# Projection tiles between SSD steps, and norms inside other stages, in a two-block kernel

### Which function is being tuned?

```python
h = rmsnorm_2(x, norm_mix_w[l])
u = h @ w_in[l]
u_ssd, u_mla = jnp.split(u, [IN_SSD], axis=-1)
# ssd_mixer(u_ssd)
z, xbc, dt = jnp.split(u, [SSD_D_INNER, SSD_D_INNER + SSD_XBC], axis=-1)
xbc = jax.nn.silu(causal_depthwise_conv(xbc, conv_w, conv_b))
dt = jax.nn.softplus(dt + dt_bias)
a_cum = jnp.cumsum(a_dt, axis=-1)
decay_in = segsum_exp(a_cum)
cb = jnp.einsum("bclgn,bcsgn->bcgls", cm, bm)
y_diag = jnp.einsum("bcgls,bgecls,bcsgep->bclgep", cb, decay_in, x_dt)
states = jnp.einsum("bclgn,bgecl,bclgep->bcgepn", bm, decay_states, x_dt)
_, prev = lax.scan(step, h0, ...)
y_off = jnp.einsum("bclgn,bcgepn,bgecl->bclgep", cm, prev, jnp.exp(a_cum))
y = (y_diag + y_off + xs * d_skip) * jax.nn.silu(z)
y = rmsnorm_2(y by group, norm_w)
# mla_mixer(u_mla)
q_lat, kv_lat, k_rope = jnp.split(u, [MLA_Q_RANK, MLA_Q_RANK + MLA_KV_RANK], axis=-1)
q = rmsnorm_2(q_lat, q_norm_w) @ w_q_up
kv = rmsnorm_2(kv_lat, kv_norm_w) @ w_kv_up
p = jax.nn.softmax(masked scores)
# and then
x = x + jnp.concatenate([y_ssd, y_mla], axis=-1) @ w_out[l]
x = x + memory_attention(rmsnorm_2(x, norm_memx_w[l]), rmsnorm_2(mem, norm_mem_w[l]), ...)
```

### What was edited?

The columns of the projection are reordered: xbc, with dt after its first half, then the latents, then z. The grid runs the first 16 tiles, with the dt chain between them; 24 more steps (three tiles) run before SSD, and the last 11 tiles run as `fill_pe` inside the 16 SSD steps. z is written raw, its silu comes at step 14, and it is multiplied in after the last step. The decays use one PSUM bank and three bf16 parts of the running sums in place of f32. Squares of the latents, of the gated groups and of the memory are made by GpSimd; the latents are normed within SSD, the groups within the attention at units 24 to 41.

```diff
+W2_ORDER = list(range(8, 16)) + [29, 16, 20, 17, 21, 18, 22, 19, 23] + list(range(24, 29)) + list(range(8))
+W2_CONV = [m for m in W2_ORDER if 8 <= m < 24]
...
+        FILLS = [[3, 3, 2] if n % 4 == 0 else [0 if n > 13 else 6 if n < 8 else 5] for n in range(16)]
+        FILLS[6], FILLS[7] = [8], [4]
...
+        GROUPS = (29, 33, 37, 41)
+        gsq = lambda g: zt(30 + g)
+        norm_t = lambda j: rs[:, 0:SEQ] if j else spare
+        FILL_SPLITS = (1, 2, 6, 12, 14, 15)
...
-            gemm_grid(L, cnt, 8, 30, n2, SEQ, src="hn", halved=True, head="post")
...
+            def after_tile(m):
+
+                if m == 11:
...
+                if m == 13:
+                    L.take("dtk", 2)
...
+            gemm_grid(L, cnt, 8, 16, n2, SEQ, src="hn", halved=True, head="post", after=after_tile)
+
+            fill = {"p": 16, "k": 0}
+
+            def fill_pe(steps):
+
+                for _ in range(steps):
+                    p, k = fill["p"], fill["k"]
+                    if k == 0:
+                        if p % 4 == 0:
+                            fill["slab"] = slab_in(L, cnt)
+                        fill["b"] = acc_open(L, cnt)
+                    w = slab_view(fill["slab"], 8, min(4, 30 - 4 * (p // 4)) * P)
+                    mm = mm_split(L, fill["b"], [x[:, k, (p % 4) * P:(p % 4 + 1) * P] for x in w], n2(k), SEQ,
+                                  k == 0, k == 7)
+                    if k == 7:
+                        L.put(mm, "acc_full")
+                        if p % 4 == 3 or p == 29:
+                            freed[fill["slab"]] = ("acc_full", L.made["acc_full"])
+                    fill["p"], fill["k"] = p + (k == 7), (k + 1) % 8
+            fill_pe(24)
...
+                pick = C("pick_b").bitcast(BF16)
                 for e in range(4):
                     hd = 4 * g + e
-                    mm = pe.matmul(ps[:, r, e * P:(e + 1) * P], ident[0:16, hd:hd + 1].to_broadcast([16, P]),
-                                   cumT[0:16, c, :], start=False, stop=e == 3)
+                    mm = pe.matmul(ps[:, 1, e * P:(e + 1) * P], pick[0:96, hd:hd + 1].to_broadcast([96, P]),
+                                   cum_b[0:96, c, :], start=False, stop=e == 3)
                 L.put(mm, "pd")
...
+            for n in range(16):
+                c, g = divmod(n, 4)
                 s0 = c * P
-                for q in range(2):
-                    if c or q:
-                        L.take("xdt")
-                    for j in range(4):
-                        mm = pe.transpose(ps[:, 4, j * P:(j + 1) * P], zt(8 + 4 * q + j)[:, s0:s0 + P], ident)
-                    L.put(mm, "px")
+                ssd_decays(n)
...
+                fill_pe(FILLS[n][-1])
+                if n == 5:
...
+                if n == 6:
...
-            for g in range(4):
-                rms_pe(L, cnt, 2, SEQ)
-
-            rms_pe(L, cnt, 3, SEQ)
-            rms_pe(L, cnt, 2, SEQ)
...
+                if n == 24:
+                    L.take("acc4", 5)
+                    b = acc_open(L, cnt)
+                    for g in range(4):
+                        for j in range(4):
+                            mm = pe.matmul(ps[:, b, 4 * g + j:4 * g + j + 1], gsq(g)[:, j * P:(j + 1) * P],
+                                           ones[:, 0:1], start=True, stop=True)
+                    L.put(mm, "acc_full")
...
+                if n in GROUPS:
+                    g = GROUPS.index(n)
+                    if g == 0:
+                        L.take("rinv")
+                    st_open(L, cnt)
+                    for j in range(4):
+                        mm = pe.matmul(ps[:, 5, j * P:(j + 1) * P],
+                                       root16[:, 4 * g + j:4 * g + j + 1].to_broadcast([P, P]), ident,
+                                       start=True, stop=True)
+                    L.put(mm, "st_full")
...
+            def mem_norm(m0):
+
+                if m0 == 0:
+                    L.take("acc4")
+                    for j in range(2):
+                        mm = pe.matmul(sums(MEM, j), zt(34)[:, j * P:(j + 1) * P], ones[:, 0:1], start=True, stop=True)
+                    L.put(mm, "sum4")
+                elif m0 == 2:
+                    spread_pe(L, cnt, MEM)
...
-            gemm_deep(L, cnt, 16, 16, 2, lambda k: zt(k), SEQ, tail="late", mid=lambda: rms_pe(L, cnt, DT, MEM))
+            gemm_deep(L, cnt, 16, 16, 2, lambda k: zt(k), SEQ, tail="late", mid=mem_norm)
...
+                if n == 14:
+                    for m in range(8):
+                        L.fin(act.activation(zt(m), zt(m), ACT.Silu), "win")
+                if n in FILL_SPLITS:
+                    split_hi_part(L, cnt)
...
+                if n == 7:
+                    L.take("root")
+                    for j in range(3):
+                        norm_in(24 + j, V("mla_q_norm_w_2", j), rs[:, 0:SEQ], "lat")
+                if n == 9:
+                    L.take("root")
+                    for j in range(2):
+                        norm_in(27 + j, V("mla_kv_norm_w_2", j), r_kv, "lat")
...
+            y_out(3, 0)
+            y_out(3, 1)
+            dve.wait_ge(sem("win"), 38)
+            for m in range(8):
+                L.fin(tt(zt(m), zt(m), zt(8 + m), ALU.mult), "gated")
...
+                if n in GROUPS:
+                    g = GROUPS.index(n)
+                    L.take("st_full")
+                    for j in range(2):
+                        ins = stt_(norm_t(j), zt(2 * g + j), V("ssd_norm_w_2", 2 * g + j), ps[:, 5, :], ALU.mult, ALU.mult)
+                        L.fin(ins, "st_free") if j else L.step(ins)
+                    for j in range(2):
+                        split_dve(L, norm_t(j), zt(2 * g + j), "mix2")
...
+            def squares_pool(acc, temp, tiles_of):
+
+                for i, x in enumerate(tiles_of):
+                    ins = pool.tensor_tensor(temp if i else acc, x, x, ALU.mult)
+                    if i:
+                        L.step(ins)
+                        ins = pool.tensor_tensor(acc, acc, temp, ALU.add)
+                    if i < len(tiles_of) - 1:
+                        L.step(ins)
...
+                if 2 <= hd < 6:
+                    L.take("gated", 2)
+                    squares_pool(gsq(hd - 2), sc[:, 1, 0:SEQ], [zt(2 * (hd - 2) + j) for j in range(2)])
+            pool.wait_ge(sem("in_m"), 16)
+            squares_pool(zt(34)[:, 0:MEM], zt(34)[:, MEM:2 * MEM], [memt[:, j, :] for j in range(DT)])
```

More of the change, by code:

```diff
@@ L64, in slab_plan @@
     deep("mlp_w2_1", 32, 8, 16, 2)
-    grid("w_in_2", 8, tiles(24) + [(3088 + x * P, P) for x in range(5)] + [(3072, 16, 3728, 32)], 4)
+    w2 = tiles(24) + [(3088 + x * P, P) for x in range(5)] + [(3072, 16, 3728, 32)]
+    grid("w_in_2", 8, [w2[m] for m in W2_ORDER], 4)
     for half in range(2):
@@ L327, in build @@
         pair_full = []
+        FILLS = [[3, 3, 2] if n % 4 == 0 else [0 if n > 13 else 6 if n < 8 else 5] for n in range(16)]
+        FILLS[6], FILLS[7] = [8], [4]
+        filled = []
+        at = 0
+        for steps in FILLS:
+            filled.append([])
+            for k in steps:
+                filled[-1].append([p for p in range(19, 30) if at < 8 * (p - 18) <= at + k])
+                at += k
+        assert at == 88, at
+        GROUPS = (29, 33, 37, 41)
+        gsq = lambda g: zt(30 + g)
+        norm_t = lambda j: rs[:, 0:SEQ] if j else spare
+        FILL_SPLITS = (1, 2, 6, 12, 14, 15)
         SPLITS = (20, 22, 23, 52, 53, 55, 57)
         units_at = []
-        four = []
+        rings = [(0, (0, 2, 4))]
         def acc_slot(n):
-            if four and four[0] <= n and (len(four) < 2 or n < four[1]):
-                return (0, 2, 4, 3)[(n - four[0]) % 4]
-            return 2 * (n % 3)
+            at, banks = [r for r in rings if r[0] <= n][-1]
+            return banks[(n - at) % len(banks)]
         def acc_open(L, cnt):
@@ L340, in acc_open, with new_ring @@
             cnt["acc"] += 1
-            ahead = 3 if len(four) == 1 else 2
-            L.take("acc_free", max(0, n - ahead - L.taken.get("acc_free", 0)))
+            L.take("acc_free", max(0, n + 1 - len(rings[-1][1]) - L.taken.get("acc_free", 0)))
             return acc_slot(n)
-        def four_banks(L, cnt):
+        def new_ring(L, cnt, banks):
             acc_drain(L, cnt)
-            four.append(cnt["acc"])
+            rings.append((cnt["acc"], banks))
         def acc_in(L, cnt):
@@ L520, in gemm_grid @@
                         freed[slab[m // 4]] = ("acc_full", L.made["acc_full"])
+                    if after and z is None:
+                        after(m)
         def norm_step_pe(L, cnt, T, z, kind, done):
@@ L551, in gemm_deep @@
                 first = False
-                if mid and m0 == 2:
-                    mid()
+                if mid:
+                    mid(m0)
             if cut == 8:
@@ L1059, in second_pe @@
[L1059 to L1067, removed]
@@ L1136, in second_pe, with ssd_turn_back @@
```

(218 more changed lines are left out.)

293 lines of the change are left out of this document (117 added, 176 removed).

### What does the profiler show before the change?

The page is one execution under the profiler, slowest core; times in us unless marked ns, Lnnn a source line. Parts: engine busy times, 40 slices in busy tenths (PEclk is TensorE's granted clock), DMA queues, the critical chain, the costliest instruction groups (busy, mean ns, idle before and its releaser), DMA issues. The chain is left out here.

```text
span 3075.1 us, 45047 instructions
## 1 busy us (share of the span) xinstructions
PE 2684.3 (87%) x17880; PEld 1933.1 (63%) x17888; DVE 1487.9 (48%) x2441; ACT 1088.8 (35%) x2032; POOL 374.0 (12%) x576
## 2 busy tenths in 40 slices
PE   6849998689999799876999999777888789989998
PEld 5727887478888666645644475355655477764445
DVE  4464333566433634445654256334434153568853
ACT  3323333243232433433322334311366244443322
POOL 0032221230022400004101230000133000000000
PEclk9959998789999899968999999855688799999999
DMA  4200000013222201100232222200011024023222
GB/s 153 103 1 1 1 2 1 1 56 121 99 98 77 76 21 42 55 28 11 102 110 96 96 83 110 76 1 1 14 35 42 14 110 161 5 83 110 101 77 83
DMA packets 29393, 189.02 MB, mean 61 GB/s; under 512 B 3136, under 2 KB 5440, under 8 KB 8192
## 3 DMA queue, kind: packets, MB, share of 16 engines
q1 hardware_dynamic: 28672, 184.29, 16.5%
q10 hardware_dynamic: 512, 1.85, 0.2%
HBM read 184.03 MB, written 2.10 MB: 61 GB/s over the span
## 5 line engine op out<-in xcount | busy, mean ns | idle before, releaser
L439 DVE SCALAR_TENSOR_TENSOR wsp<-raw_w,wsp 128x2048 f16<-128x2048 f32 (+2 forms) x180 | 399.6, 2220 | 261.8 <-ACT wsp L419 254.2
L402 PE MATMUL ps<-hn,wsp 128*128 128x512 f16 x1968 | 428.1, 381 | 4.4 <-DVEq L239 4.4
L397 PE MATMUL ps<-hn,wsp 128*128 128x256 f16 (+1 forms) x2976 | 358.6, 284 | 45.4 <-DVEq L239 15.2
L419 ACT ACTIVATE wsp<-raw_w 128x2048 f16<-128x2048 f32 (+2 forms) x180 | 327.0, 1816 | 118.2 <-PE ps L400 48.2
L397 PEld LDWEIGHTS ps<-hn,wsp 128*128 128x128 f16 x2976 | 299.9, 102 | 101.4 <-POOL hn L862 16.6
L402 PE MATMUL ps<-big,wsp 128*128 128x512 f16 (+1 forms) x1740 | 345.6, 360 | 5.8 <-DVE big L390 4.2
L400 PE MATMUL ps<-hn,wsp 128*128 128x264 f16 x2880 | 340.9, 283 | 7.3 <-DVE hn L688 7.3
L402 PEld LDWEIGHTS ps<-hn,wsp 128*128 128x128 f16 x1968 | 193.1, 98 | 238.5 <-DVEq L239 4.7
L400 PEld LDWEIGHTS ps<-hn,wsp 128*128 128x128 f16 x2880 | 288.3, 100 | 56.3 <-issue 7.5
L402 PEld LDWEIGHTS ps<-big,wsp 128*128 128x128 f16 x1740 | 172.3, 100 | 170.2 <-issue 10.7
L397 PE MATMUL ps<-big,wsp 128*128 128x256 f16 (+1 forms) x1800 | 210.5, 280 | 21.0 <-DVEq L239 15.1
(11 more groups left out here) (366 smaller groups left out, 3627.6 us busy)
## 6 DMA issues: line engine op xcount, KB each, us to landing
raw_w<-slabs SPq DMA_DIRECT2D x162, 1024.0 KB, 4.9
raw_w<-slabs SPq DMA_DIRECT2D x10, 512.0 KB, 5.4
raw_w<-slabs SPq DMA_DIRECT2D x8, 384.0 KB, 4.8
h<-xin SPq DMA_DIRECT2D x1, 2112.0 KB, 7.8
out<-hn SPq DMA_DIRECT2D x8, 256.0 KB, 2.4
big<-memx ACTq DMA_DIRECT2D x1, 1024.0 KB, 4.7
sml<-small SPq DMA_DIRECT2D x1, 768.0 KB, 10.7
cst<-consts SPq DMA_DIRECT2D x1, 738.0 KB, 9.0
```

Of the source, the lines that this page charges most:

```text
L397: mm = L.eng.matmul(ps[:rows, b, 0:T // 2], lhsT, rhs[:, z, :], start=first, stop=last)
L402: mm = L.eng.matmul(two(ps[:rows, b, 0:T]), lhsT, rhs, start=first, stop=last)
L419: L.fin(L.eng.activation(wsp[:, n % NW, 0, lo:hi], raw_w[:, q % 2, 0:hi - lo], ACT.Copy, scale=WSCALE), "hi")
L439: L.fin(L.eng.scalar_tensor_tensor(wsp[:, n % NW, 1, lo:hi], raw_w[:, q % 2, 0:hi - lo], WSCALE, wsp[:, n % NW, 0, lo:hi], ALU.mult, ALU.s ...
```

### How long did it take before?

| what | value |
|---|---|
| time, median of 3 | 3078.28 us |
| time of the profiled execution | 3076.91 us |
| its span | 3075.1 us |
| TensorE (PE) busy | 2684.3 us, 87% |
| VectorE (DVE) busy | 1487.9 us, 48% |
| ScalarE (ACT) busy | 1088.8 us, 35% |
| GpSimd (POOL) busy | 374.0 us, 12% |
| granted TensorE clock, mean | 0.893 |

### What was predicted before the run?

TensorE sets the end: full in the projection, later waiting and slow at a low clock. Projection -57, dt chain -21, SSD -10, norms -43, memory norm -20, +10 and +8 give -133 us: 2945 us, range 2905 to 2990.

### Faster or slower?

New time over old: 0.9632, so faster.

The changed kernel takes 2964.41 us (median of four runs, 2957.88 to 2965.58) against 3076.64 us for the kernel before in the runs beside it: a ratio of 0.9632, 95% interval 0.9613 to 0.9652, or 112 us less. The profiled execution has a span of 2963.4 us, against 3075.1.

What follows compares the result with a forecast made beforehand.

Steps and rivals of the forecast that it cites:

- Projection and dt chain: Before SSD: 264 matmuls leave the projection, -57 us; dt chain runs behind tiles, -21; convolutions starting at the first tiles, +8.
- SSD: SSD steps: fills of about 4 us cover exponentials and product; own matmuls fall from 108 to about 60 us; 150 to 140.
- the forecast allowed 23 us: In SSD, added to 117 us of matmuls: 23 us for handovers at chunk starts, single banks, added VectorE and ScalarE work.
- Norms out of the line: Norms between SSD and attention: sums and squares move into SSD, the attention and GpSimd, -43 us.
- Memory norm: Norm of the memory, where TensorE idled 14.96 us before the matmuls at 2465.7 us: -20 us.
- The term that failed: Attention and SSD's end: norms of the groups, and silu and gating of z, add about +10 us.
- The path named to the other side: Clock not lifted, 264 matmuls cost 114 us, SSD steps serial +40, group norms stall attention 30: about 3090 us; slower 0.03.

### Why was the prediction right, and where it was not?

The kernel was forecast at 2945 us in a range of 2905 to 2990 and takes 2964: the direction and most of the sum held. One term was three times too small, and one step put down to the clock what came in part from lighter decays.

**The main cause of the gain is that 11 of the 30 projection tiles now run while the SSD steps wait.** With those tiles put back ahead of SSD, and all else as changed, the kernel takes 3017.8 us instead of 2964.4: they are worth 53.4 of the 112 us. SSD is 145.1 us long without them and 145.5 us with them: by an estimate from TensorE's busy time there (84.6 and 113.7 us) and the tiles' 57 us, about 28 us come out of SSD's own matmuls, which got faster, and about 29 out of its waits. The other gains are read from the traces: 47.2 us of norms between SSD and the attention are gone, about 12 us by the dt chain that now runs between tiles (the stretch up to SSD is 69.2 us shorter, of which the 264 moved matmuls at 0.216 us are 57), and 23.4 us of the memory's norm inside `w_out`. About 30 us are lost again, nearly all in the attention.

**Projection and dt chain** (forecast -57 and -21, with +8 for convolutions that start earlier: -70): -69.2, measured as one stretch, so that -21 and +8 were not seen apart.

**SSD** (forecast 150 to 140 with the fill in it): 150.2 to 145.5. The step said that a fill of 4 us covers a step's exponentials and product and lifts the clock, so that SSD's own matmuls run at nearly double speed. In the main it did: the granted clock in SSD rose from 0.56 to 0.90, that is, TensorE was mostly at 2.4 GHz where it had mostly been at 1.2, and SSD's own matmuls took about 57 us (an estimate: 113.7 busy less the tiles' 57) where they had taken 108.0. But the fill did only 28 of these 51 us: with the tiles ahead of SSD the own matmuls already took 84.6 us, at a clock of 0.65, mostly because the decays' matmuls are half as many, in bf16 (8.9 us in place of 28.2). The forecast had put nearly all of it down to the clock and given the decays no number. That the clock shortens the stage was tested by itself. In the kernel with the tiles ahead of SSD, 126 matmuls that nobody reads were put between the steps: 27 us of work more, and SSD fell from 145.1 to 129.4 us, the clock rose from 0.65 to 0.88, the whole kernel from 3017.8 to 2999.4 us. Here the Trainium skill ("TensorE: Matmul & The Clock Gate", What's actually happening) says that the throttled state is the default and that activity releases it; the trace agrees, 0.65 without and 0.88 with the idle matmuls. Beside the busy time the forecast allowed 23 us; TensorE is idle for 31.8. The largest parts of that are two stalls, 7.8 us where VectorE norms the latent's three tiles in one piece after a weight split, and 9.2 us where ScalarE makes eight silus in one piece between two table loads. That they explain the 5.5 us missing was read from the trace and not tested.

**Norms out of the line** (forecast -43): -47.2. **Memory norm** (forecast -20): -23.4.

**The term that failed: "about +10 for the norms of the groups in the attention and for the silu and gating of z at SSD's end".** The attention alone became 28.2 us longer (187.4 to 215.7), the way to its first scores 2.2 us; the silu's stall of 9.2 us, which this term was to cover too, is counted in SSD above. With the group norms left out the attention takes 191.7 us, so they cost 24.0 us. The forecast gave no working for the +10. Spare time is not what was short: VectorE is busy for 98 of 216 us. What counts is order. In the attention's steps (units) VectorE works ahead of TensorE; at a group it stood still for about 4 us until TensorE had made the spread (the matmuls that lay the group's root over all partitions), and then normed two tiles for more than 5 us in one piece, and the next maximum on VectorE, exponential on ScalarE and turn of the probabilities on TensorE waited behind it. With the norm moved one unit later the wait was gone and the attention took 207.9 us; with the spread one unit earlier and one tile per unit it took 196.2 us and the kernel 2939.2 us, the same instructions all done. So of the 24.0 us that the group norms cost in the attention, 7.7 went with the wait for the spread and 11.8 more with the pieces of one tile; 4.5 remain. The other 4.2 us by which the attention is longer stay unexplained.

**The path named to the other side** had three parts. That the fill might not lift the clock and cost 114 us did not happen, nor did SSD's steps grow by 40 us through the single decay bank: without tiles SSD takes 145.1 us against 150.2 before. But the third part, group norms that stall the attention by 30 us, came with 24.0, though the forecast itself counted only +10. The sum of that path was wrong too: with the forecast's other terms its three parts give about 3130 us (3078, less 133 for projection, dt chain, norms and memory norm with the +8 in it, and 114, 40 and 30 more), not 3090.

### What carries over to other kernels?

A stage of short handovers between engines costs twice, once in waits and once in TensorE's clock; independent matmuls put between the handovers can be free altogether, because they fill waits and make the stage's own matmuls faster: here 57 us of them took the place of about 29 us of waits and 28 us of slower matmuls. Work that is moved into an engine's spare time should be cut to the lead that the engine has there, and its input should be ready when it comes: norms of two tiles in a piece cost 24 us here, of one tile at a time, with their input ready, 4.5 us. Total busy time did not tell that; the idle time ahead of each moved piece, and what waits behind it, did.

### What did the runs show of the hardware that was not expected?

Matmuls whose product nobody reads shortened a stage: 126 of them, 27 us at 0.216 us each, made an SSD without projection tiles 15.6 us shorter (145.1 to 129.4).

VectorE's f16 splits (a cast and a subtraction) were slower while GpSimd worked: in the changed kernel's attention the cast of 128x512 took 0.43 us by itself, and 1.15 us at 2222.50 us, when GpSimd was rotating the queries; the subtraction at 2223.68 us took 1.64 us in place of 0.69. The product that reads PSUM kept its 1.53 us for two. GpSimd's three operations at that place:

```profile
2220.76 1.27 POOL L2927 TENSOR_TENSOR wk<-wk 32x512 f32<-32x512 f32 x1 [13.22 <-ACTq L240]
2222.11 1.26 POOL L2928 TENSOR_TENSOR wk<-wk 32x512 f32<-32x512 f32 x1
2223.45 1.33 POOL L2929 TENSOR_TENSOR wk<-wk 32x512 f32<-32x512 f32 x1
```

The slow cast ends at 2223.65 us and the slow subtraction at 2225.32, each about half a microsecond or less after the end of a GpSimd operation (2223.37 and 2224.78); the second pair, after GpSimd was done, ran at full speed. The Trainium skill ("SBUF — State Buffer", Who interferes with whom) says that VectorE and GpSimd share a pair of ports that the operation issued first holds for its whole length while the other is blocked. The rows agree with it in their order, and only roughly in size: what is left after the GpSimd operation's end, 0.28 and 0.54 us, is less than the 0.43 and 0.69 us of the operations alone. No run took GpSimd's work away from that place.

The extra time of the splits in the changed kernel is 1.25 us in the first group and 1.7 in each of the other three, 6.3 us in all. With the norm one unit later it is 3.3 us, and with single tiles 3.8. So it can be at most 3 of the 7.7 us that the later norm gave back, and none of the 11.8 us that single tiles gave beyond that.
